# Head-wise norms with the variances as 32 columns of tokens, spread back by products with the identity

### Which function is being tuned?

```python
def group_norm(x, n_groups, g, b, eps):
    xf = x.astype(jnp.float32).reshape(shp[:-1] + (n_groups, shp[-1] // n_groups))
    mu = xf.mean(-1, keepdims=True)
    var = jnp.square(xf - mu).mean(-1, keepdims=True)
    y = ((xf - mu) * lax.rsqrt(var + eps)).reshape(shp).astype(x.dtype)
    return y * g + b
# conv:  silu(group_norm(conv, 4, ...));  RWKV:  (group_norm(o, 4, ...) + bonus) * gate
```

### Which lines change?

Variances: the squares of 128 channels x 128 tokens become the stationary operand, and two columns of `mean64` (one for each group) are the moving one. The result has tokens in the partitions and 2 columns; 16 such products fill 32 columns of one bank. One root (ScalarE) and one reciprocal (VectorE) on 128x32 follow. `spread` then brings each column back to 64 channels by a product with the identity (32 products of 128x64 with 128 columns), into the banks of the means, and VectorE multiplies straight from there.

In the input stage the steps are put in other places of each engine's list. In the RWKV block the gain goes into the multiplication, the bias into the addition of the bonus, and what GpSimd did (bonus, gate) goes to VectorE.

```diff
@@ class GroupNorm
     def variances(self, pe, mean64):
         for n in range(4):
             pe.wait_ge(self.sq_ready, n + 1)
-            self.nc.tensor.matmul(self.bank[n], mean64, self.sq[n], start=True, stop=True).then_inc(self.var_done, 1)
+            for cols, at in self.tiles(n):
+                mm = self.nc.tensor.matmul(self.var[:, at], self.sq[n][:, cols], mean64[:, 0:P:HD], start=True, stop=True)
+        mm.then_inc(self.var_done, 1)
+
+    def spread(self, pe, ident):
+        pe.wait_ge(self.inv_ready, 1)
+        for n in range(4):
+            for cols, at in self.tiles(n):
+                for h in range(2):
+                    mm = self.nc.tensor.matmul(self.bank[n][h * HD:(h + 1) * HD, cols],
+                                               self.inv[:, at.start + h:at.start + h + 1].to_broadcast([P, HD]), ident, start=True, stop=True)
+            mm.then_inc(self.spread_done, 1)
 
     def roots(self, act):
-        for n in range(4):
-            act.wait_ge(self.var_done, n + 1)
-            self.nc.scalar.activation(self.std[n], self.bank[n], ACT.Sqrt, bias=self.eps).then_inc(self.std_ready, 1)
+        act.wait_ge(self.var_done, 1)
+        self.nc.scalar.activation(self.std, self.var, ACT.Sqrt, bias=self.eps).then_inc(self.std_ready, 1)
 
-    def divide(self, dve, link, n):
-        dve.wait_ge(self.std_ready, n + 1)
-        link(self.nc.vector.reciprocal(self.std[n], self.std[n]))
-        return self.nc.vector.tensor_tensor(self.parts[n], self.parts[n], self.std[n], ALU.mult)
+    def invert(self, dve):
+        dve.wait_ge(self.std_ready, 1)
+        self.nc.vector.reciprocal(self.inv, self.std).then_inc(self.inv_ready, 1)
+
+    def divide(self, dve, n):
+        dve.wait_ge(self.spread_done, n + 1)
+        return self.nc.vector.tensor_tensor(self.parts[n], self.parts[n], self.bank[n], ALU.mult)
@@ input stage, VectorE: token shifts n = 0, 2, 4, 6, then the key norm
+                if n == 2:
+                    norm.centre(dve, link)
                 if n == 6:
+                    norm.invert(dve)
                     measure_values()
...
             dve.sem_inc(shifted, 1)
+            for n in range(4):
+                norm.divide(dve, n).then_inc(conv_normed, 1)
...
             normalise_values()
-            norm.centre(dve, link)
-            for n in range(4):
-                norm.divide(dve, link, n).then_inc(conv_normed, 1)
@@ input stage, ScalarE
             for i in range(AFTER, AFTER + 4):
                 evacuate(i)
+            norm.roots(act)
+            evacuate(AFTER + 4, range(1))
...
-            evacuate(AFTER + 4)
+            evacuate(AFTER + 4, range(1, 2))
+            act.wait_ge(kk_sum, 1)
+            nc.scalar.activation(kk_tmp, ..., ACT.Sqrt, scale=float(HD)).then_inc(kk_norm, 1)
...
-            norm.roots(act)
-            evacuate(AFTER + 5, range(1))
-            act.wait_ge(kk_sum, 1)
-            nc.scalar.activation(kk_tmp, ..., ACT.Sqrt, scale=float(HD)).then_inc(kk_norm, 1)
-            evacuate(AFTER + 5, range(1, 2))
...
+            evacuate(AFTER + 5)
             evacuate(AFTER + 6)
@@ input stage, TensorE
-            with pe.Fori(AFTER, AFTER + 4) as i:
+            with pe.Fori(AFTER, AFTER + 3) as i:
                 for j in range(2):
                     project_tile(i, j)
+            project_tile(AFTER + 3, 0)
             pe.wait_ge(conv_done, 1)
             pe.wait_ge(nat_kept, 1)
             norm.means(pe, M.mean64)
-            for j in range(2):
-                project_tile(AFTER + 4, j)
+            project_tile(AFTER + 3, 1)
             norm.variances(pe, M.mean64)
-            project_tile(AFTER + 5, 0)
+            project_tile(AFTER + 4, 0)
+            norm.spread(pe, M.ident)
+            project_tile(AFTER + 4, 1)
             pe.wait_ge(kk_sq, 1)
-            pe.wait_ge(norm.std_ready, 4)
+            pe.wait_ge(conv_normed, 4)
...
-            project_tile(AFTER + 5, 1)
+            project_tile(AFTER + 5, 0)
...  (the gMLP's mixing, 32 products of 128x64 with 128 columns)
+            project_tile(AFTER + 5, 1)
             for j in range(2):
                 project_tile(AFTER + 6, j)
@@ RWKV, the block of the norm
                 norm.means(pe, M.mean64)
                 norm.variances(pe, M.mean64)
+                norm.spread(pe, M.ident)
...
                 norm.centre(dve, link)
+                norm.invert(dve)
                 for n in range(4):
-                    link(norm.divide(dve, link, n))
-                    nc.vector.tensor_scalar(out_part[n], out_part[n], vec[:, n // 2, 5:6], vec[:, n // 2, 6:7],
-                                            ALU.mult, ALU.add).then_inc(o_normed, 1)
-
-            @block.gpsimd
-            def _(pool):
-                for n in range(4):
-                    cols = slice(n % 2 * HALF, n % 2 * HALF + HALF)
-                    pool.wait_ge(o_normed, n + 1)
-                    nc.gpsimd.tensor_tensor(out_part[n], out_part[n], bonus[:, n // 2, cols], ALU.add).then_inc(with_bonus, 1)
-                    pool.wait_ge(with_bonus, n + 1)
-                    nc.gpsimd.tensor_tensor(out_part[n], out_part[n], gate[:, n // 2, cols], ALU.mult)
+                    c, cols = n // 2, slice(n % 2 * HALF, n % 2 * HALF + HALF)
+                    dve.wait_ge(norm.spread_done, n + 1)
+                    link(nc.vector.scalar_tensor_tensor(out=out_part[n], in0=out_part[n], scalar=vec[:, c, 5:6], in1=norm.bank[n],
+                                                        op0=ALU.mult, op1=ALU.mult))
+                    link(nc.vector.scalar_tensor_tensor(out=out_part[n], in0=out_part[n], scalar=vec[:, c, 6:7], in1=bonus[:, c, cols],
+                                                        op0=ALU.add, op1=ALU.add))
+                    nc.vector.tensor_tensor(out_part[n], out_part[n], gate[:, c, cols], ALU.mult)
```

More of the change, by code:

```diff
@@ L76, with __init__, tiles @@
 class GroupNorm:
-    def __init__(self, nc, sem, name, parts, bank, sq, std, eps):
-        self.nc, self.parts, self.bank, self.sq, self.std, self.eps = nc, parts, bank, sq, std, eps
-        self.mean_done, self.sq_ready, self.var_done, self.std_ready = (sem(name + n) for n in ("mean", "sq", "var", "std"))
+    def __init__(self, nc, sem, name, parts, bank, sq, std, inv, eps):
+        self.nc, self.parts, self.bank, self.sq, self.std, self.inv, self.eps = nc, parts, bank, sq, std, inv, eps
+        self.var = bank[0][:, 0:4 * TT]
+        self.mean_done, self.sq_ready, self.var_done, self.std_ready, self.inv_ready, self.spread_done = (
+            sem(name + n) for n in ("mean", "sq", "var", "std", "inv", "spread"))
+    def tiles(self, n):
+        return [(slice(q * P, (q + 1) * P), slice(2 * (2 * (4 * (n % 2) + q) + n // 2), 2 * (2 * (4 * (n % 2) + q) + n // 2) + 2))
+                for q in range(4)]
     def means(self, pe, mean64):
@@ L150, in stage_input @@
         spare = actT[:, :, :].rearrange("p k t -> p (k t)")
-        sq, std = (spare[:, x * 4 * HALF:(x + 1) * 4 * HALF].rearrange("p (n c) -> p n c", n=4) for x in range(2))
+        sq = spare[:, 0:4 * HALF].rearrange("p (n c) -> p n c", n=4)
         gm_tmp = spare[:, 0:2 * T].rearrange("p (c t n) -> p c t n", c=2, n=P)
@@ L158, in stage_input @@
         mv = consts[:, 1344:1344 + 4 * TT].rearrange("p (t x) -> p t x", x=4)
+        std, inv = consts[:, 1412:1444], consts[:, 1444:1476]
         conv_gn = consts[:, 1408:1412].rearrange("p (c x) -> p c x", c=2)
@@ L164, in stage_input @@
         norm = GroupNorm(nc, sem, "conv_", [head[:, CONV_V + n // 2, n % 2 * HALF:n % 2 * HALF + HALF] for n in range(4)],
-                         [ps[:, 4 + n, :] for n in range(4)], *([x[:, n, :] for n in range(4)] for x in (sq, std)), M.ln_eps)
+                         [ps[:, 4 + n, :] for n in range(4)], [sq[:, n, :] for n in range(4)], std, inv, M.ln_eps)
         block = ctx.enter_context(nc.Block())
@@ L415, in _ @@
             nc.scalar.activation(rest[:, RW_GD, :], rest[:, RW_GD, :], ACT.Sigmoid)
-            evacuate(AFTER + 4)
+            evacuate(AFTER + 4, range(1, 2))
+            act.wait_ge(kk_sum, 1)
+            nc.scalar.activation(kk_tmp, ps[:, 4:8, :].rearrange("p (c b) n -> p c (b n)", c=2), ACT.Sqrt,
+                                 scale=float(HD)).then_inc(kk_norm, 1)
             for j in range(2):
@@ L420, in _ @@
             nc.scalar.activation(u, u, ACT.Gelu_apprx_tanh).then_inc(gelu_u, 1)
-            norm.roots(act)
-            evacuate(AFTER + 5, range(1))
-            act.wait_ge(kk_sum, 1)
-            nc.scalar.activation(kk_tmp, ps[:, 4:8, :].rearrange("p (c b) n -> p c (b n)", c=2), ACT.Sqrt,
-                                 scale=float(HD)).then_inc(kk_norm, 1)
-            evacuate(AFTER + 5, range(1, 2))
             act.wait_ge(conv_gn_in, 16)
@@ L1551, in stage_rwkv @@
         norm = GroupNorm(nc, s, "gn_", out_part, [ps[:, n, :] for n in range(4)],
```

(5 more changed lines are left out.)

### Where does the old version spend its time?

How to read it: one execution, slowest core, us unless ns; L and a number is a source line. 1 busy time by engine, 2 the same in 40 slices (tenths; PEclk the granted TensorE clock), 3 DMA queues, 4 the chain that set the end, 5 groups by cost and what they waited for, 6 DMA issues and landing times. The chain is left out here.

```text
span 1823.5 us, 25428 instructions
## 1 busy us (share of the span) xinstructions
PE 1573.7 (86%) x10029; PEld 1197.4 (66%) x10030; DVE 968.0 (53%) x1434; ACT 560.6 (31%) x811; POOL 313.4 (17%) x239
## 2 busy tenths in 40 slices
PE   4999978789998499939959999999369999999987
PEld 3898756456664389817836567688257777777753
DVE  7099995534341755565512012345465558555847
ACT  4210132322234211122101022211145457545743
POOL 4354412500000200021246000022000000000011
PEclk9999989889998799969979999999669999999999
DMA  6211103000000000013247111022346759666985
GB/s 234 78 53 48 44 24 120 9 1 1 0 1 14 1 3 4 3 55 141 81 178 251 62 55 69 16 89 81 162 185 230 294 214 386 264 249 273 380 316 201
DMA packets 41390, 221.98 MB, mean 122 GB/s; under 512 B 6753, under 2 KB 9569, under 8 KB 32737
## 3 DMA queue, kind: packets, MB, share of 16 engines
q1 hardware_dynamic: 24464, 161.25, 23.3%
q0 software_dynamic: 9648, 33.75, 5.3%
q10 hardware_dynamic: 7200, 25.86, 3.6%
HBM read 183.10 MB, written 37.75 MB: 121 GB/s over the span
## 5 line engine op out<-in xcount | busy, mean ns | idle before, releaser
L2175 PE MATMUL ps<-ex_w_hi,ex_x_hi 128*128 128x512 f32 x352 | 140.5, 399 | 4.3 <-DVE ex_x_lo L2119 4.3
L2175 PE MATMUL ps<-ex_w_lo,ex_x_hi 128*128 128x512 f32 x352 | 140.2, 398 | 0.0
L2175 PE MATMUL ps<-ex_w_hi,ex_x_lo 128*128 128x512 f32 x352 | 140.1, 398 | 0.0
L442 PE MATMUL ps<-x_hi,w_hi 128*128 128x512 f32 x288 | 115.8, 402 | 0.0
L442 PE MATMUL ps<-x_lo,w_hi 128*128 128x512 f32 x288 | 114.1, 396 | 0.0
L442 PE MATMUL ps<-x_hi,w_lo 128*128 128x512 f32 x288 | 113.9, 396 | 0.0
L73 POOL TENSOR_TENSOR o_y<-o_z,o_gb 128x1024 f32<-128x1024 f32 x16 | 48.3, 3021 | 370.8 <-DVE o_z L67 370.8
L1759 PE MATMUL ps<-actT,xa_wq 128*128 128x512 f32 x256 | 110.5, 592 | 0.0
L280 DVE SCALAR_TENSOR_TENSOR head<-actT,conv_w,head 128x1024 f32<-128x1024 f32 x60 | 102.5, 1748 | 1.1
L1697 DVE COPY xa_qT<-ps 128x1024 f32<-128x1024 f32 x4 | 4.9, 1224 | 165.9 <-PE ps L1759 165.9
L1759 PEld LDWEIGHTS ps<-actT,xa_wq 128*128 128x128 f32 x256 | 48.6, 190 | 59.5 <-issue 59.3
(11 more groups left out here) (449 smaller groups left out, 3676.2 us busy)
## 6 DMA issues: line engine op xcount, KB each, us to landing
w_gate<-in_moe_wg SPq DMA_DIRECT2D x16, 2048.0 KB, 8.1
w_up<-in_moe_wu SPq DMA_DIRECT2D x16, 2048.0 KB, 10.6
w_down<-in_moe_wd SPq DMA_DIRECT2D x16, 2048.0 KB, 12.4
y_dram<-ex_y ACTq DMA_DIRECT2D x23, 512.0 KB, 10.8
w_raw<-in_w_t SPq DMA_DIRECT2D x22, 512.0 KB, 3.5
y_dram<-xa_zero_row POOLq DMA_DIRECT2D x17, 512.0 KB, 12.9
o_res<-x_dram SPq DMA_DIRECT2D x16, 512.0 KB, 3.3
x_dram<-o_y ACTq DMA_DIRECT2D x16, 512.0 KB, 3.0
```

What stands on the lines that cost most here:

```text
L442: mm = nc.tensor.matmul(ps[:, 2 * j + n, :], left[:, j, k, :], right[:, k, half], start=k == x == 0, stop=k == KT - 1 and x == 2)
L2175: mm = nc.tensor.matmul(ps[:, bank, :], left[:, k, :], right, start=k == z == 0, stop=k == KT - 1 and z == 2)
```

### What were the times without the change?

| what | value |
|---|---|
| median time of 3 runs | 1829.98 us (1828.91 to 1833.41) |
| profiled execution: its time / its span | 1825.27 / 1823.5 us |
| TensorE busy | 1573.7 us (86%) |
| VectorE busy | 968.0 us (53%) |
| ScalarE busy | 560.6 us (31%) |
| GpSimd busy | 313.4 us (17%) |
| granted TensorE clock, mean | 0.943 |

### What did the forecast say?

It took TensorE to bound the input stage and VectorE the RWKV norm, which stands alone. Gains of about 9 us (16 - 3.5 - 3 - 0.5) and 9 us sum to 18: 1830 - 18 = 1812 us, between 1806 and 1819.

### What happened to the run time?

The edit saved 0.76% of the run time.

The changed kernel takes 1815.78 us (median of 4 runs, 1814.70 to 1818.66), against 1830.13 us before: 14.35 us less, a ratio of 0.9924 with a 95% interval of 0.9903 to 0.9944. The profiled execution took 1818.66 us (span 1816.9), the slowest of the four. The profiled one of before took 1825.27 us, while the medians of before in this study lie at 1830 to 1831. So the two spans differ by 6.6 us only. The change is therefore read stage by stage, not from the spans.

What follows compares the result with a forecast made beforehand.

Steps and rivals of the forecast that it cites:

- TensorE's wait for the squares vanishes: Input stage: centring moves before the second token shift, so TensorE's 10.9 us wait for VectorE's squares should vanish.
- The spread at 3.5 us of TensorE: Input stage: the spread costs TensorE what the mixing's 32 products of the same shape cost, 3.5 us.
- The variances at 3 us: Input stage: 16 products of two columns with twice as wide weights cost TensorE an estimated 3 us.
- the stage's gain: Input stage: 16 us of idle time and variances, less 3.5, 3 and 0.5, gives about 9 us.
- Half a microsecond: Input stage: 0.5 us subtracted from the gain; the key's squares expected at most 1 us after TensorE wants them.
- RWKV's norm at 12 us: RWKV norm, alone on VectorE: 21 us from first reciprocal to GpSimd's last operation becomes 12, a gain of 9 us.
- The twelve operations: RWKV norm: 12 operations of 128x512 at 0.69 us each, 8.3 us; those with a scalar may take more.
- The short steps before them: RWKV norm: small variances, root, reciprocal and first part of the spread, handed over in about 3.5 us.
- all after it moves up unchanged: After the RWKV norm: everything later simply starts earlier, so its 9 us gain is kept.
- The way to a slower kernel: Input stage waits exceed the old 11 us; small products cost three times their price in both places: near 1837 us; slower: 0.02.

### Why was the prediction right in its direction, and too large?

The main cause of the 14.35 us is two separate gains, which add. In the input stage TensorE no longer stands idle for 10.9 us before the variances, as VectorE now centres before TensorE needs the squares; the stage ends 5.8 us earlier. In RWKV's norm, which runs alone, four reciprocals of 3.35 us each have become one of 0.35 us, and the block is 7.5 us shorter: 5.1 us of that came with the short reciprocals while the bonus and the gate were left on GpSimd (that kernel took 1820.4 us), and 2.4 us more with these on VectorE. With one half of the change alone the kernel took 1825.2 us (input stage) and 1823.2 us (RWKV), from 1830.8.

- **That TensorE's wait for the squares vanishes** held. What the prediction leaves unsaid is that the new order alone does it: with wide variances and long reciprocals in the new order the stage ended 11.6 us earlier than before, with the 32 columns 5.8. In this stage the small format costs 5.8 us, as TensorE is the engine that is short and VectorE has room. The prediction subtracted the spread and the variances without setting them against the 3.0 us that four wide products cost at the full clock. (The whole kernel took 1812.8 us in that form and 1815.8 with the 32 columns; the intervals overlap, so the 5.8 us are shown by the stage's end alone.)
- **The spread at 3.5 us of TensorE**, taken from products of the same shape, held: 3.6 us.
- **The variances at 3 us** is the term that was mis-sized. Their weight loads alone set a pace of 3.5 us. In the changed kernel the granted clock fell to 1.2 GHz while they ran, so they took 4.0 us, and the tile behind them 2.8 us more than its 11.2. So their price was 6.8 us, and the stage's gain 5.8 us and not 9. Half a microsecond was set aside for the key's squares coming late, and TensorE did not wait for it. It was the two-column products that let the clock fall: in four of four profiles with them in the input stage the clock behind them was 0.50 to 0.69; with the same weight loads but 128 columns for each product it was 1.00, and they took 3.5 us. There the stage ended 3.2 us earlier than in the changed kernel (295.98 against 299.16), though the whole, 1815.0 us, can't be told from the changed kernel's 1815.8.
- The Trainium skill, TensorE: Matmul & The Clock Gate, section What's actually happening, says that a monitor sets the clock by how busy the engine has lately been. By the profile's busy time alone the trace does not bear this out, as TensorE was busy without a gap in both forms. The granted clock was 0.50 to 0.69 behind the two-column products and 1.00 behind those of 128 columns.
- **RWKV's norm at 12 us** came out at 13.6 us (from where the first long reciprocal began, 5.3 us after the first centring operation, to the end of the last product), so 7.5 us were gained and not 9. The twelve operations took 8.8 us as against 8.3, because those with a scalar take 0.75 us and not 0.69. The short steps before them took 4.8 and not 3.5 us: root, reciprocal and spread each wait for the one before, and the spread's first part came 2.1 us after the reciprocal at the fallen clock, 1.2 us with 128 columns in the variances. In two other profiles of the same block, where the clock fell later, the block took 19.0 and not 19.8 us.
- **That all after it moves up unchanged** held: from the output stage's first transfer to the end it was 1012.3 us before and 1011.8 to 1015.0 us in the changed kernel and its variants, and the two halves' 5.6 and 7.6 us make up the whole gain within the spread of the runs. One run does not fit so well: with the input stage changed and RWKV's norm 1.3 us longer than before (long reciprocals, the rest on VectorE) the kernel took 1829.3 us where its two blocks speak for 1826. Of the 3.5 us, 1.6 lie between the two blocks in its profile; the rest stays open.
- The way to a slower kernel, in which VectorE falls behind and TensorE waits at the spread, the key sums or the mixing, did not come about: TensorE waits nowhere in the changed input stage. VectorE had 26.6 us of room at the stage's end.

### What carries over to other kernels?

First ask which engine is short where a norm sits. A small format that trades VectorE's reciprocals for TensorE's products pays where VectorE's work stands alone at the end, and costs where TensorE is full and only waits for an order that could be changed. Products with few columns are not cheap because they are small: their pace is that of the weight loads, and what they do to the clock is paid by the work behind them, so look at the granted clock behind them and try more columns if it falls. Here that ended the stage 3.2 us earlier; a gain of the whole kernel it did not show.

### What did the runs show of the hardware?

- 32 records of products with two columns took 3.6 us at the full clock and 32 with 128 columns 3.7 us (3.5 us to the next tile's start in both): the 128x128 weight loads, about 0.12 us for each record, set the pace in both. Where the clock fell among the two-column products they took 4.1 to 4.5 us.
- In the changed kernel the granted clock fell during an unbroken row of two-column products and was 0.50 in the 5.5 us behind it, with TensorE busy throughout. With the input stage changed alone it fell just behind the row, and was 0.69 on average in the same stretch.
- How long it stayed down differed between profiles: the tile behind them took 14.0 us in the changed kernel and 12.9 us with the input stage changed alone, where TensorE's products in this stage are the same, against 11.2 us at the full clock.
- A reciprocal on VectorE took 3.35 us for 128x512 and a product 0.69 us: the reciprocal is the operation whose number of columns is worth cutting.
